# Rotary halves swapped by TensorE matmuls, transposes moved inside the expert pass, and one wait moved ahead of the expert loop

### What is the reference?

```python
for layer in range(2):                       # 272 positions (16 meta tokens + 256 frames), width 1024
    proj = rms_norm(h_res, attn_norm[layer]) @ w_in[layer]
    r_q, r_k, r_v, r_g, c_q, c_kv, k_rope = jnp.split(proj, IN_SPLITS, axis=-1)
    rq, rk = rope(to_heads(r_q, 4), pos) * 128 ** -0.5, rope(to_heads(r_k, 4), pos)
    y_ret = retention(rq, rk, to_heads(r_v, 4))            # then norm, gain, silu(r_g)
    y_mla = latent_attention(c_q, c_kv, k_rope, ...)       # rotates 64 values of each q head, and k_rope
    h_res = h_res + jnp.concatenate([y_ret, y_mla], axis=-1) @ w_out[layer]
    hn = rms_norm(h_res, ffn_norm[layer])
    h_res = h_res + (swiglu(hn, ...) if layer == 0 else moe_swiglu(hn, ...))
out = rms_norm(h_res, final_norm)[:, 16:]

def rope(t, pos):
    t1, t2 = tf[..., : d // 2], tf[..., d // 2:]
    return jnp.concatenate([t1 * cos - t2 * sin, t1 * sin + t2 * cos], axis=-1)

def moe_swiglu(h, router_w, w_gate, w_up, w_down):
    top_val, top_idx = lax.top_k(h @ router_w, 2)          # softmax of the two gives the gates
    for e in range(8):
        out = out + gate_dense[..., e:e + 1] * swiglu(h, w_gate[e], w_up[e], w_down[e])
```

### What was edited?

Rotary tiles: ScalarE makes one copy of a projection, TensorE multiplies it by a signed permutation matrix (`swap`) into banks 4 and 5, and VectorE reads the swapped tile from there. The query tiles `qpe0` and `qpe1` come ahead of the four `qn`. Expert pass: `turn_rows` and the last `turn_hidden` come right after the up matmuls of the last chunk, rows first, behind a wait for the hidden tile before it, and ahead of both units of `down(c - 1)`; ScalarE and VectorE take the rows and then the hidden tile. Ahead of the passes: GpSimd issues the store of `acc` to `acc_rows` earlier, no longer behind the gates, and ScalarE waits for `gates_ready` once, before its loop. Two matrices are added to the constants, and the sin tables lose their sign.

```diff
--- before.py
+++ after.py
@@ -84,7 +84,7 @@
 
 C_COS, C_SIN, C_COS64, C_SIN64 = 0, L, 2 * L, 3 * L
 C_ID = 4 * L
-C_TRI, C_IOTA = C_ID + P, C_ID + 2 * P
+C_TRI, C_SW, C_SW64, C_IOTA = C_ID + P, C_ID + 2 * P, C_ID + 3 * P, C_ID + 4 * P
 C_LOW = C_IOTA + CAP
 C_PACK = C_LOW + EXPERTS * EXPERTS
 C_ROW = C_PACK + 7 * P // 4
@@ -95,7 +95,7 @@
 
 
 OUTS = (["ckv", "kpe", "cq0", "cq1", "q0", "sckv", "scq", "q1", "q2", "q3", "k0", "k1", "k2", "k3",
-         "qn0", "qn1", "qpe0", "qn2", "qpe1", "qn3", "kn0", "kn1", "kn2", "kn3", "v0", "v1", "v2",
+         "qpe0", "qpe1", "qn0", "qn1", "qn2", "qn3", "kn0", "kn1", "kn2", "kn3", "v0", "v1", "v2",
          "rv0", "rv1", "rv2", "g0", "yM0", "g1", "yM1", "g2", "yM2", "yM3", "yR0", "sM", "yR1", "yR2", "bM0", "bM1",
          "yR3", "bM2", "bM3", "g3", "sR", "bR0", "bR1", "bR2", "bR3"])
 N_OUTS = len(OUTS)
@@ -206,7 +206,6 @@
         rv, vm = carve3(3, 512), carve3(3, 512)
         qpe, kpe, ckv, cq = carve3(2, L), carve(L), carve(L), carve3(2, L)
         raw = carve3(3, L)
-        turned = rg[:, 0:3, :]
         rot = carve(L)
         std = carve3(HEADS, L)
         STx, STy = carve3(2, DECAY), carve3(2, L)
@@ -260,7 +259,7 @@
         sq_ready, ms_done, std_ready, hn_ready, h_added = (
             sem("sq_ready"), sem("ms_done"), sem("std_ready"), sem("hn_ready"), sem("h_added"))
         out_done, out_free = sem("out_done"), sem("out_free")
-        rot_ready, rope_done = sem("rot_ready"), sem("rope_done")
+        swap_done, swap_read, rope_done = sem("swap_done"), sem("swap_read"), sem("rope_done")
         c_ready = sem("c_ready")
         sc_done, sc_free, p1_ready, exp_done, p2_ready = (
             sem("sc_done"), sem("sc_free"), sem("p1_ready"), sem("exp_done"), sem("p2_ready"))
@@ -415,6 +414,7 @@
             pool.wait_ge(gain_in, 16)
             pool.wait_ge(tok_free, 4)
             nc.gpsimd.memset(x_rows, 0.0).then_inc(rows_set, 1)
+            pool.dma_start(acc_rows[0:FRAMES, :].rearrange("(t p) d -> p t d", t=2), acc[:, :, :]).then_inc(acc_out, 16)
             pool.wait_ge(tokhn_ready, 4)
             pool.dma_start(hn_rows.rearrange("(t p) d -> p t d", t=2), hn_tok[:, :, :]).then_inc(hn_out, 16)
             pool.wait_ge(table_out, 16)
@@ -428,8 +428,6 @@
             pool.dma_start(slot_sb[:, :, :], slots).then_inc(table_in, 16)
             pool.wait_ge(table_in, 16)
             nc.gpsimd.tensor_copy(slot_gate[:, 1:SLOT_COLS + 1, :], slot_sb[:, :, 1:2].bitcast(F32)).then_inc(gates_ready, 1)
-            pool.wait_ge(gates_ready, 1)
-            pool.dma_start(acc_rows[0:FRAMES, :].rearrange("(t p) d -> p t d", t=2), acc[:, :, :]).then_inc(acc_out, 16)
             pool.wait_ge(rows_set, 1)
             pool.wait_ge(hn_out, 16)
 
@@ -535,15 +533,22 @@
                                     k == 0, k == DK - 1, out_done if k == DK - 1 else None)
                     used_up.append((w_used, 1))
 
+                def swap(r):
+
+                    pe.wait_ge(out_free, o_(ROPES[r], layer) + 1)
+                    if r >= 2:
+                        pe.wait_ge(swap_read, layer * N_ROPES + r - 1)
+                    m = col(C_SW64) if "pe" in ROPES[r] else col(C_SW)
+                    mm(bank[4 + r % 2][:, 0:L], m, raw[:, r % 3, :], True, True, swap_done)
+
                 def ones_sum(name, srcs):
                     dst = rot_bank(name)
                     for i, x in enumerate(srcs):
                         mm(dst, ones, x, i == 0, i == len(srcs) - 1, out_done if i == len(srcs) - 1 else None)
 
-                def up_q(name):
-                    tile = int(name[-1]) + (2 if name[1] == "n" else 0)
+                def up_q(name, tile):
                     dst = rot_bank(name)
-                    if name == "qn0":
+                    if tile == 0:
                         arrived(pe, u0 + U_UQ)
                         pe.wait_ge(c_ready, 3 * layer + 3)
                     w = slot(u0 + U_UQ)[:, 0:UQ_COLS].rearrange("p (k c) -> p k c", k=2)
@@ -572,7 +577,7 @@
                 def pair(u):
 
                     if u == 0:
-                        pass
+                        pe.wait_ge(swap_read, N_ROPES * (layer + 1))
                     elif u == 1:
                         pe.wait_ge(sc_free, HEADS * (layer + 1))
                     elif u < 6:
@@ -636,6 +641,7 @@
                 proj_first(("ckv", "kpe"))
                 proj("cq0", 1, 0)
                 pe.wait_ge(const_in, 16)
+                swap(0)
                 proj("cq1", 1, 1)
                 proj("q0", 2, 0)
                 pe.wait_ge(out_free, o_("cq1", layer) + 1)
@@ -643,8 +649,14 @@
                 ones_sum("scq", [sq3[:, 1, :], sq3[:, 2, :]])
                 for r, name in enumerate(ROPES[2:9], start=1):
                     proj(name, 2 + r // 2, r % 2)
-                for name in OUTS[OUTS.index("qn0"):OUTS.index("kn0")]:
-                    up_q(name)
+                    swap(r)
+                up_q("qpe0", 0)
+                up_q("qpe1", 1)
+                swap(8)
+                for h in range(HEADS):
+                    up_q(f"qn{h}", 2 + h)
+                    if h in (0, 2):
+                        swap(9 + h // 2)
                 used_up.append((direct_used, 1))
                 arrived(pe, u0 + U_UKV)
                 w = slot(u0 + U_UKV)
@@ -862,9 +874,6 @@
 
                 def down(c):
                     for i in range(2):
-                        if (c, i) == (MOE_CHUNKS - 2, 1):
-                            turn_hidden(c + 1)
-                            turn_rows(it)
                         w = [x.rearrange("p (f n) -> p f n", f=2) for x in ready(("d", c, i))]
                         if i == 0:
                             pe.wait_ge(e_a, it * MOE_CHUNKS + c + 1)
@@ -885,6 +894,10 @@
                     into("g", c)
                     turn_hidden(c - 1)
                     into("u", c)
+                    if c == MOE_CHUNKS - 1:
+                        pe.wait_ge(e_a, it * MOE_CHUNKS + c)
+                        turn_rows(it)
+                        turn_hidden(c)
                     down(c - 1)
                 down(MOE_CHUNKS - 1)
                 assert not used_up
@@ -968,13 +981,7 @@
                     r = ROPES.index(name)
                     if r >= 3:
                         act.wait_ge(rope_done, layer * N_ROPES + r - 2)
-                    s = src(name)
-                    half = ROPE // 2 if "pe" in name else P // 2
-                    A(raw[:, r % 3, :], s, ACT.Copy)
-                    for p in range(0, P, 2 * half):
-                        A(turned[p:p + half, r % 3, :], s[p + half:p + 2 * half, :], ACT.Copy)
-                        x = A(turned[p + half:p + 2 * half, r % 3, :], s[p:p + half, :], ACT.Copy)
-                    x.then_inc(out_free, 1)
+                    keep(name, raw[:, r % 3, :])
 
                 def exps(h):
                     act.wait_ge(p1_ready, HEADS * layer + h + 1)
@@ -999,15 +1006,12 @@
                 keep_raw("q0")
                 root("sckv", std[:, 0, :], KVR)
                 root("scq", std[:, 1, :], QR)
-                for name in ROPES[2:9]:
+                for name in ROPES[2:]:
                     keep_raw(name)
                     if name in ("q1", "q3", "k1", "k3"):
                         high(b + 5 + ["q1", "q3", "k1", "k3"].index(name))
-                for name in OUTS[OUTS.index("qn0"):OUTS.index("kn0")]:
-                    if name[1] == "n":
-                        keep(name, qn[:, int(name[-1]), :])
-                    else:
-                        keep_raw(name)
+                for h in range(HEADS):
+                    keep(f"qn{h}", qn[:, h, :])
                 for h in range(HEADS):
                     keep(f"kn{h}", kn[:, h, :])
                 for t, (_, rows) in enumerate(TILES):
@@ -1122,9 +1126,9 @@
                     high_of(m + HSLOTS)
                     if (kind, i) == ("g", 1) and c:
                         hidden(c - 1)
-                    if (kind, c, i) == ("d", MOE_CHUNKS - 2, 0):
-                        hidden(c + 1)
+                    if (kind, c, i) == ("u", MOE_CHUNKS - 1, 1):
                         take(it + 1)
+                        hidden(c)
 
             norm(0, mid=(0,), after=range(1, HSLOTS))
             attention(0)
@@ -1142,6 +1146,7 @@
             A(warm[:, :], eps_sb[:, :], ACT.Silu)
             take(0)
             act.wait_ge(y_zero, 1)
+            act.wait_ge(gates_ready, 1)
             act.wait_ge(rounds_ready, 1)
             rounds = act.value_load(rounds_sb[0:1, 0:1], min_val=1, max_val=2)
             with act.Fori(0, rounds) as r:
@@ -1218,11 +1223,12 @@
                     dve.wait_ge(out_free, o_(name, layer) + 1)
                     V.tensor_tensor(dst, raw[:, r % 3, :], col(cos, L), ALU.mult).then_inc(link_sem, 1)
                     chain[0] += 1
+                    dve.wait_ge(swap_done, layer * N_ROPES + r + 1)
                     if layer or r:
```

(17 more changed lines are left out.)

### What did one profiled run look like?

How to read it: one execution, slowest core, us unless ns; L and a number is a source line. 1 busy time by engine, 2 the same in 40 slices (tenths; PEclk the granted TensorE clock), 3 DMA queues, 4 the chain that set the end, 5 groups by cost and what they waited for, 6 DMA issues and landing times.

```text
span 1567.9 us, 21768 instructions
## 1 busy us (share of the span) xinstructions
PE 1533.8 (98%) x8368; PEld 1314.9 (84%) x8368; DVE 1207.4 (77%) x1015; ACT 1010.3 (64%) x938; POOL 35.3 (2%) x41
## 2 busy tenths in 40 slices
PE   9999999999999999999999999999999999999997
PEld 8778899999996798888887887887887887887885
DVE  5735566656684468888898888888888988888887
ACT  5645443333464557777777777777777777777775
POOL 0000000000000003000000000000000000000000
PEclk9999999999999999999999999999999999999998
DMA  8314444454333249999999999999999999999992
GB/s 335 133 69 162 149 175 161 164 191 184 128 122 134 90 155 363 397 350 391 370 355 388 372 361 385 381 355 377 372 376 365 384 376 354 394 376 348 420 359 109
DMA packets 64563, 447.91 MB, mean 286 GB/s; under 512 B 8105, under 2 KB 8137, under 8 KB 12160
## 3 DMA queue, kind: packets, MB, share of 16 engines
q1 hardware_dynamic: 61200, 438.02, 72.3%
q0 software_dynamic: 3312, 9.18, 2.1%
HBM read 442.20 MB, written 7.36 MB: 287 GB/s over the span
## 4 chain that ended last, share of the span: by engine, by line
PE 90%; DVE 4%; ACT 4%; issue 2%; DVEq 0%; ACTq 0%; POOL 0%; POOLq 0%
PE bank L485 88%; ACT w_hi L1110 2%; PE bank L489 2%; DVE w_lo L1454 1%; DVE sq L1195 0%; DVE scratch L1184 0%; DVE parts L1459 0%; ACT w_hi L919 0%; ACT scratch L1094 0%; DVE w_lo L1178 0%; DVE parts L1190 0%; ACT scratch L975 0%; ACT scratch L976 0%; DVE scratch L1403 0%; ACT scratch L957 0%
## 5 line engine op out<-in xcount | busy, mean ns | idle before, releaser
L485 PE MATMUL bank<-w_hi,parts 128*128 128x512 f32 x2784 | 866.3, 392 | 12.0 <-DVE parts L1459 8.8
L1454 DVE TENSOR_TENSOR w_lo<-ring,w_hi 128x2048 fp32r<-128x2048 f32 x288 | 659.7, 2293 | 105.2 <-ACT w_hi L1110 101.8
L1110 ACT ACTIVATE w_hi<-ring 128x2048 fp32r<-128x2048 f32 x288 | 551.9, 1919 | 187.3 <-PE bank L485 159.9
L485 PEld LDWEIGHTS bank<-w_hi,parts 128*128 128x128 f32 x2784 | 516.8, 188 | 123.2 <-DVE w_lo L1454 16.9
L485 PE MATMUL bank<-w_lo,parts 128*128 128x512 f32 x1392 | 542.9, 390 | 0.0
L485 PE MATMUL bank<-parts,w_hi 128*128 128x272 f32 (+1 forms) x2112 | 405.7, 290 | 6.1 <-DVE parts L1190 2.5
L485 PEld LDWEIGHTS bank<-parts,w_hi 128*128 128x128 f32 x2112 | 332.1, 188 | 9.0 <-DVE parts L1190 3.1
L485 PEld LDWEIGHTS bank<-w_lo,parts 128*128 128x128 f32 x1392 | 261.3, 188 | 55.5
L485 PE MATMUL bank<-parts,w_lo 128*128 128x272 f32 (+1 forms) x1056 | 303.3, 287 | 0.0
L1178 DVE TENSOR_TENSOR w_lo<-ring,w_hi 128x2048 fp32r<-128x2048 f32 x72 | 163.5, 2288 | 73.2 <-ACT w_hi L919 73.2
L485 PEld LDWEIGHTS bank<-parts,w_lo 128*128 128x128 f32 x1056 | 199.0, 188 | 0.4
(11 more groups left out here) (160 smaller groups left out, 626.6 us busy)
## 6 DMA issues: line engine op xcount, KB each, us to landing
ring<-stream SPq DMA_DIRECT2D x360, 1024.0 KB, 6.6
hT<-stream SPq DMA_DIRECT2D x48, 1024.0 KB, 7.0
ring<-stream SPq DMA_DIRECT2D x2, 976.0 KB, 4.7
ring<-stream SPq DMA_DIRECT2D x2, 768.0 KB, 9.9
c_sb<-consts SPq DMA_DIRECT2D x1, 1136.0 KB, 10.5
hT<-h SPq DMA_DIRECT2D x2, 544.0 KB, 4.4
ring<-stream SPq DMA_DIRECT2D x2, 544.0 KB
ring<-stream SPq DMA_DIRECT2D x2, 512.0 KB
```

The lines of the kernel that those rows point to most:

```text
L485: return release(nc.tensor.matmul(dst, lhsT, rhs, start=start, stop=stop), inc)
L1110: A(w_hi[:, n % HSLOTS, :], moe_slot(m), ACT.Copy).then_inc(split_hi, 1)
L1454: V.tensor_tensor(w_lo[:, n % HSLOTS, :], moe_slot(m), w_hi[:, n % HSLOTS, :].bitcast(F32), ALU.subtract).then_inc(split_lo, 1)
```

### How fast was the old version?

| | |
|---|---|
| median of 3 runs | 1569.67 us (1569.59 to 1570.16) |
| profiled execution: its own time, span | 1569.67 us, 1567.9 us |
| granted TensorE clock, mean | 0.996 |
| PE / PE weight load busy | 1533.8 us (98%) / 1314.9 us (84%) |
| DVE / ACT / POOL busy | 1207.4 us (77%) / 1010.3 us (64%) / 35.3 us (2%) |
| moved by DMA | 447.91 MB, mean 286 GB/s |
| chain that ended last | PE 90%, DVE 4%, ACT 4%, issue 2% |

### Did it help?

The edit cost 1.6% of the run time.

The kernel after takes 1595.59 us (1594.98 to 1595.75, 4 runs) against 1569.74 us: ratio 1.0164, 95% interval 1.0146 to 1.0181, or 25.9 us more. The profiled execution has a span of 1592.6 us against 1567.9 us.

A forecast was written before the change was run, and what follows sets the result against it. TensorE, busy for 98% of the span, was taken to bound all three places, so added matmuls and waits come out nearly whole. The terms 18 + 1 + 5 + 2 = +26 us gave 1596 us, range 1585 to 1605 us.

The forecast's parts named there:

- wait ahead of the loop, with restart: Ahead of the expert loop: ScalarE waits for the gates, TensorE runs dry and restarts slower; 18 + 1 us.
- expert passes: End of each pass: TensorE stands 1.8 us, the 1.1 us low-part wait goes; net +0.6 us, eight times: +5 us.
- rotary tiles: Two attention layers: 22 added matmuls at 0.26 us, +6 us, less perhaps 4 us from fewer ScalarE copies: +2 us.
- The wait: Ahead of the expert loop: ScalarE waits 22 us for the gates, TensorE has two split units; less 4 us: +18 us.
- That allowance: Ahead of the expert loop: with the weight stream stopped, scatter and read-back may come earlier; 4 us off.
- The restart: After the pause ahead of the expert loop: TensorE may be slower for a moment, which no row prices; 1 us allowed.
- 4 us of relief: Attention layers: ScalarE's fewer copies give back perhaps 4 us where small query tiles wait for evictions.

### Why was the prediction right in its total, and wrong in the sizes of its terms?

**The main cause.** A single wait of ScalarE for the gates, placed ahead of the expert loop, makes 14 of the 26 us. It holds back the split of the third weight unit, so TensorE runs out after two units, stands 12.7 us, and restarts at half its clock, where it loses 1.75 us. Put alone into the kernel before, that one line took it from 1569.5 to 1584.1 us; moved in the kernel after to the tail of a pass, where the gates are first needed, it gave back 14.9 us. The store of the accumulator, which the change also moved, isn't needed for any of it: with the wait alone the store was where it had been. The three parts alone cost 14.5 (wait), 7.8 (rotary tiles) and 3.7 us (passes), together 26.0 us against 25.9 us for the whole change. The 95% interval of each is 4 to 5 us wide, so an agreement to 0.1 us is chance; that the parts make up the whole within a few us is shown. It fits that TensorE, busy for 97% of the span, is the bound in all three places; no run varied this.

| part | forecast | measured alone |
|---|---|---|
| wait ahead of the loop, with restart | +19 us | +14.5 us |
| expert passes | +5 us | +3.7 us |
| rotary tiles | +2 us | +7.8 us |
| sum | +26 us | +26.0 us |

**The wait: mechanism right, size too large.** The forecast took the 22 us from ScalarE's entry to the gates as the length of the pause, and took off 4 us because the weight stream would stop beside them. That allowance was too small. From the last write of the token pairs to the copy of the gates it was 590.51 to 610.35 us before, 19.8 us, and 597.66 to 607.27 us after, 9.6 us: 10.2 us fewer. There are two reasons. The two waits for DMAs, for the scatters and for the read-back, fell by 6.4 us (4.95 and 4.62 us before, 1.74 and 1.42 us after); the share of time that the DMA engines were busy was 0.98 during the former and 0.02 and 0.12 during the latter. Issuing the scatters took 3.8 us less: the last three took 2.54, 1.87 and 2.33 us before and about 1.0 us each after. This the forecast didn't have, and it isn't the stream. In the kernel after, the first two scatters took 1.05 and 1.00 us while the DMA share was 0.99 and 1.01 and VectorE was idle; with the rotary part alone one took 2.50 us beside VectorE, most of them at a DMA share of 0.00. What goes with it in every run is VectorE's subtraction, which reads two weight tiles from SBUF. Each of the twelve scatters that began while one was under way ended 0.83 to 0.88 us after that subtraction did; each of the twelve others took 0.96 to 1.06 us, also where a subtraction began within it. The Trainium skill, page "GPSIMD Engine Reference", section "Specifications", says that GpSimd's SBUF interfaces are shared with VectorE, with contention from VectorE instructions that have two SBUF inputs. The trace agrees with that. So ScalarE's wait stopped VectorE and then the stream, and thereby shortened itself; the forecast had the direction of this and less than half of it.

**The restart: real, about twice the 1 us allowed.** After the pause the granted clock was 0.50, which is 1.2 GHz, from 614 to 616 us, 0.53 in the next two, and then 1.00. The eight matmuls from 614.32 us on took 3.57 us until the next one started at 617.89, where at the full clock three take 0.68 us, so eight 1.8 us: 1.75 us lost. The Trainium skill, page "TensorE: Matmul & The Clock Gate", section "What's actually happening", gives 1.2 GHz for an engine that was idle and 2.4 GHz for a busy one, and the two levels here are these.

**The passes: mechanism right, 1.3 us too large.** The forecast was that the transposes of the last hidden tile, moved ahead of a down unit, would wait for VectorE's product, 1.8 us, and would save the later wait of 1.1 us for the low part. The waits were 1.56 and 1.1 us, eight times each: 12.5 - 8.8 = 3.7 us, which is also what the part alone took, against the 5 us forecast. The eight row transposes, which cover part of the new wait, are 1.03 us long where the forecast had 0.8. The new wait is longer because VectorE finishes a 2.29 us subtraction before it comes to the product, and only eight row transposes cover that, where before a unit of twelve matmuls did.

**The rotary tiles: the failed step.** The forecast priced a swap at 15.7 / 60 = 0.26 us, from a row of 60 records of matmuls with as many columns. But those 60 records are 30 matmuls, since each matmul whose operands aren't split leaves two records, as the 22 swaps left 44. Among the matmuls of the projections a swap adds 0.46 us to TensorE's step (24 matmuls and a swap 3.49 us, 24 matmuls 3.03 us). At 0.46 us, 22 swaps are 10.1 us, and the forecast had 6. It also set against them 4 us of relief from ScalarE's fewer copies. The first expert matmul started 7.15 us later, so 10.1 - 7.15 = 3.0 us came back. TensorE's rows had 2.4 us of waits for those copies; what the weight loads ahead of the same matmuls waited is the same idle time seen twice. The net cost is then 7.15 us where 2 were forecast; the part alone measured 7.8 us, with an interval of 5.3 to 10.7. The rest of ScalarE's 20.5 us of saved work was worth nothing, as before its weight copies ahead of the expert passes it had idled 89.6 us until TensorE freed their buffers.

The total came out within 1 us because this term was about 6 us too small and the other two together about 6 us too large. That is luck, not accuracy.

### What carries over to other kernels?

A wait belongs where its value is first used, not at the door of the loop: ahead of a software pipeline it stops every stage behind it once the work already prepared is used up, and here one line cost more than 22 extra matmuls and eight reordered passes together. To price an instruction from a group, first check how many records one of it leaves, read its cost from the starts of the engine that runs it, and count a wait of a weight load and of its matmul once. Work moved from an engine with slack to the one that bounds costs its full price, less only the waits for the other engine that it removes (here 10.1 us less 3.0 us), and work moved ahead of its cover swaps one wait for another.

### What did the runs show of the hardware?

A stop of TensorE can speed up what it waits for. With the weight stream and VectorE's subtractions stopped, the scatter, read-back and copy of a small table took 9.6 us instead of 19.8 us, and with the wait moved to the tail of a pass they took 20.8 us again (597.58 to 618.41 us). A small scatter that GpSimd begins in the middle of VectorE's subtraction of two SBUF tiles ended 0.83 to 0.88 us after that subtraction, twelve times of twelve, and took up to 2.87 us instead of 1.0; with VectorE idle a full weight stream didn't slow it (1.00 us at a DMA share of 1.0). And a pause of 12.7 us cost 1.75 us more through the clock.
